# Attention steps of a fused mixer layer spaced evenly over the groups of the gate and spatial halves

### What does this kernel compute?

```python
mod = silu(c) @ w_ada + b_ada
shift, scale, gate = split(mod, 3)
h = rms_norm(x, norm_g) * (1 + scale) + shift
q, k, v, g_attn, u, v_s, g_sgu = split(h @ w_in, splits)     # w_in: 2048 x 5376
attn = sliding_window_sink_attention(q, k, v, sinks) * silu(g_attn)
       # 16 query heads of 64, 2 kv heads, window 128, in blocks of 128 queries
sgu = u * (tril(w_s) @ layer_norm(v_s) + b_s) * silu(g_sgu)   # chunks of 128 tokens, 8 groups
y = concat(attn, sgu) @ w_out                                # w_out: 2048 x 2048
return rms_norm(x + gate * y, final_g)
```

### What was edited?

The list of positions is replaced. Before, 10 steps stand in groups 20 to 26 at a distance of 0.7 group, 8 at the ends of groups 27 to 34, 10 in groups 35 to 42 at 0.78, and 7 at the ends of output groups 43 to 49. After, all 35 stand at a distance of 0.63 group from 20.5 on, the last at group 41, position 14. Groups 42 to 49 have no step. Two of the new positions (29 and 34) come out at 15.

```diff
-STEP_POS = [(int(20.5 + 0.7 * k), int((20.5 + 0.7 * k) % 1 * 16)) for k in range(10)]
-STEP_POS += [(VS0 + k, 15) for k in range(8)]
-STEP_POS += [(int(35.8 + 0.78 * k), int((35.8 + 0.78 * k) % 1 * 16)) for k in range(10)]
-STEP_POS += [(OUT0 + k, 15) for k in range(7)]
+STEP_POS = [(int(20.5 + 0.63 * k), int((20.5 + 0.63 * k) % 1 * 16)) for k in range(35)]
```

### What does the profiler show before the change?

The page is one execution under the profiler, slowest core; times in us unless marked ns, Lnnn a source line. Parts: engine busy times, 40 slices in busy tenths (PEclk is TensorE's granted clock), DMA queues, the critical chain, the costliest instruction groups (busy, mean ns, idle before and its releaser), DMA issues.

```text
span 587.3 us, 9173 instructions; the slowest of 8 cores (583.9 to 587.3 us)
## 1 busy us (share of the span) xinstructions
PE 508.4 (87%) x2953; PEld 244.2 (42%) x3002; DVE 278.0 (47%) x528; ACT 189.2 (32%) x542; POOL 128.6 (22%) x142
## 2 busy tenths in 40 slices
PE   0335689889999998999999999999996999999992
PEld 0333434344444465544444444444442444444440
DVE  1343311664101024446455556577678655855553
ACT  1566123000010114246553242355554253111121
POOL 5121200100000002100100221210002343577771
PEclk9999589999999998899999999999998999999997
DMA  8999999999999749999996479399943930553314
GB/s 218 225 261 236 161 155 159 153 156 158 157 156 138 101 63 148 202 151 160 158 155 88 48 111 129 42 152 161 158 62 112 175 145 2 215 214 145 145 71 143
DMA packets 61568, 85.05 MB, mean 145 GB/s; under 512 B 1274, under 2 KB 57682, under 8 KB 58196
## 3 DMA queue, kind: packets, MB, share of 16 engines
q0 software_dynamic: 55728, 55.58, 69.4%
q1 hardware_dynamic: 4612, 28.33, 13.7%
q10 hardware_dynamic: 1184, 0.57, 0.5%
HBM read 131.66 MB, written 8.39 MB: 238 GB/s over the span
## 4 chain that ended last, share of the span: by engine, by line
PE 70%; DMA 12%; DVE 7%; issue 5%; ACT 3%; POOL 2%; DVEq 0%; ACTq 0%; another core or an unknown queue 0%; POOLq 0%; SPq 0%
PE pp L841 68%; DMA ring<-w_ada 6%; DMA aT<-x 4%; DMA hTa<-ln_g 2%; PE pp L954 1%; ACT vn L463 1%; POOL hTa L441 1%; DVE hTa L592 1%; DVE aT L589 1%; DVE mrow L592 1%; ACT cacta L577 0%; ACT sb_P L541 0%; DVE pp L718 0%; DVE sb_lnst L787 0%; DVE gatea L592 0%
## 5 line engine op out<-in xcount | busy, mean ns | idle before, releaser
L841 PE MATMUL pp<-hTa,ring 128*128 128x512 bf16 x748 | 173.5, 385 | 11.2 <-DVE hTa L589 4.1
L841 PE MATMUL pp<-ring,aT 128*128 128x512 bf16 x499 | 114.2, 385 | 6.9 <-DVE mrow L592 6.1
L841 PEld LDWEIGHTS pp<-hTa,ring 128*128 128x128 bf16 x768 | 74.2, 99 | 103.6 <-issue 27.2
L841 PEld LDWEIGHTS pp<-ring,aT 128*128 128x128 bf16 x512 | 49.8, 99 | 65.9 <-issue 10.3
L532 ACT ACTIVATE sb_P<-sb_P,sb_rden 128x128 bf16<-128x128 bf16 x128 | 40.9, 390 | 98.1 <-DVE sb_rden L733 98.1
L841 PE MATMUL pp<-ring,hTa 128*128 128x512 bf16 x249 | 56.6, 379 | 0.8 <-issue 0.6
L541 ACT ACTIVATE sb_P<-pp,sb_nmax 128x129 bf16<-128x129 f32 x128 | 45.5, 370 | 30.5 <-DVE sb_nmax L726 30.5
L441 POOL TENSOR_TENSOR hTa<-hTa 128x512 f32<-128x512 f32 x31 | 50.9, 1660 | 13.8 <-DVE hTa L583 10.3
L577 ACT ACTIVATE cacta<-hTa 128x512 bf16<-128x512 f32 x32 | 20.2, 631 | 63.8 <-POOL hTa L441 61.3
L841 PEld LDWEIGHTS pp<-ring,hTa 128*128 128x128 bf16 x256 | 24.3, 98 | 31.6 <-issue 4.5
L862 PE MATMUL pp<-sb_ident,aT 128*128 128x128 bf16 x144 | 15.2, 289 | 24.1 <-DVE aT L589 24.1
(11 more groups left out here) (132 smaller groups left out, 545.7 us busy)
## 6 DMA issues: line engine op xcount, KB each, us to landing
ring<-w_ada POOLq DMA_DIRECT2D x9, 2048.0 KB, 34.8
ring<-w_in POOLq DMA_DIRECT2D x8, 2048.0 KB, 45.2
aT<-x SPq DMA_DIRECT2D x9, 1024.0 KB, 10.8
ring<-w_out POOLq DMA_DIRECT2D x4, 2048.0 KB, 25.3
hTa<-x SPq DMA_DIRECT2D x8, 1024.0 KB, 5.5
y<-hTa SPq DMA_DIRECT2D x7, 1024.0 KB, 4.1
vn<-w_ada POOLq DMA_DIRECT2D x3, 2048.0 KB, 46.6
aT<-w_in POOLq DMA_DIRECT2D x1, 2048.0 KB, 61.8
```

Of the source, the lines that this page charges most:

```text
L841: return e.matmul(out, lhsT=lhs, rhs=rhs, start=start, stop=stop)
```

### What were the times without the change?

| | before |
|---|---|
| time, median of 3 runs | 591.35 us (588.77 to 680.55) |
| the profiled execution's own time | 588.83 us |
| its span on the slowest core (cores: 583.9 to 587.3) | 587.3 us |
| TensorE busy (matmul) | 508.4 us, 87% |
| VectorE busy | 278.0 us, 47% |
| ScalarE busy | 189.2 us, 32% |
| GpSimd busy | 128.6 us, 22% |
| chain that ended last | TensorE 70%, DMA 12%, VectorE 7% |

### What did the forecast say?

The prediction took TensorE as the limit where the steps move, its matmuls running back to back. A gain of 6 us and 5 us of new waits summed to about -1 us: 588 us, range 580 to 597.

### Did it help?

The edit cost 2.2% of the run time.

The kernel after took 614.8 us as the median of four runs (602.7 to 624.1); in two of these the cores of one die ran at a lower clock, and the comparison leaves them out, like the run of 680.6 us of the kernel before. It gives a ratio of 1.0221, with a 95% interval of 1.0143 to 1.0300: 2.2% slower, about 13 us. The profiled execution took 605.9 us (588.8 before).

What follows compares the result with a forecast made beforehand.

Steps and rivals of the forecast that it cites:

- sum of what comes: Spatial-value groups: TensorE waits added by the closer steps, 5 us in all.
- the gain it counted on: Ahead of the output stage: 4.8 us of wait and 2.5 us of slow matmuls go, 1 us returns; about 6 us.
- the waits behind VectorE: Spatial-value groups: the next scores wait 1.3 us for exponentials behind the layer norm, in about four to five groups; 5 us.
- The wait for the last gate product: Start of the output stage: the first output group catches up with the last gate product, put at 1 us.
- the other side: VectorE's chain slips 2 us in each of sixteen groups, slow matmuls behind some waits: 607 us; slower by over 2%: 0.09.

### Why was the prediction wrong?

The prediction was 588 us (580 to 597) and a change within 2%; the kernel took 2.2% more (interval 1.4% to 3.0%), some 603 us. The step that failed is its sum of what comes, 5 us of waits in the groups with a layer norm and nothing anywhere else, where 12.6 us were measured. That is 7.6 us of a miss of some 14; another 3.6 us are missing from the gain it counted on (2.4 us in place of 6), and about 2 lie in the start-up.

In what follows, a group is 32 matmuls of 512 columns, in 16 positions; a step is one piece of attention that runs beside them, and 30/9 is group 30, position 9. The spatial values (groups 27 to 34) have a layer norm, the spatial gate (35 to 42) a tanh; groups 43 to 58 are the output stage. Groups go to two PSUM pairs in turn. A gate row is a short product of 16 matmuls in the middle of groups 23, 28, 30 and 33 that ScalarE copies out, and the mix are the 8 small matmuls of the spatial mixing, whose results VectorE reads in the mix addition.

**The main cause.** Between the first tanh of the gate half and the output stage the kernel needs 18.6 us more (217.8 against 199.2 us, medians of eight cores), and only 6.0 us of it are the steps that moved in. Most of the other 12.6 us is TensorE waiting for VectorE and ScalarE, 9 to 11 us where there had been 0.7; another 1.6 us on the median core are matmuls at the lower clock level behind such a wait, and about 1 us is not broken down. Of the waits, 6.4 to 7.7 us are for the masked probabilities of the step before. Steps now follow each other after 10 positions (20 matmuls, 4.5 us), and where a group begins between them or just ahead of the first, VectorE evacuates the ended group first (4.1 us with the layer norm) and finishes the step up to 1.9 us too late. With VectorE's order changed at three such places, and TensorE's untouched, the three largest of the waits (1.9, 1.8 and 1.7 us) were gone, 1.8 us came back at two others, and the stretch was 3.9 us shorter. And 2.5 us are one wait for a gate row that stood behind a step in ScalarE's list; with that step moved by one position the stretch was 4.7 us shorter, in a single run (3.0 us of waits, the rest slow matmuls). The two edits together would account for 8.6 of the 12.6 us; they were not tried in one kernel. Nothing of this shows in the busy times of VectorE, ScalarE and GpSimd, which are nearly the same in both kernels. It lies in the fixed order of the lists. The Trainium skill, in its page "PSUM — Partial Sum Buffer", section "Engine vs sequencer instructions", states that the queues of ScalarE, VectorE and GpSimd are strict FIFO. The trace agrees: the gate row, computed by 349.4 us, is evacuated at 354.9 us, behind all of the step's work.

**Step 1: the waits behind VectorE, put at 5 us.** The prediction added up one chain, from a group's end through the layer norm to the exponentials (7.65 us), and set it against 6.3 us until TensorE wants the next scores: 1.3 us of wait, in four to five of the groups with a layer norm. The mechanism was right; where it was applied was not, and its size was a little low. Behind layer norms there were three waits, 0.9, 0.3 and 1.9 us, 3.1 in all. Another 4.6 us (0.5, 1.8, 0.5 and 1.7) came in the spatial gate half, for which the sum had nothing: there VectorE evacuates with two operations of 1.2 and 1.3 us behind ScalarE's tanh, and steps at the start of a group stand behind that. Together 7.7 us, 6.4 on one core. The largest was 1.9 and not 1.3 us, since TensorE was at the step sooner than the 6.3 us allow (its scores would have been due 6.05 us after the layer norm began) and went on 0.3 us after it was released. TensorE also stops one place earlier than the prediction had it, at the front of the step, for the masked probabilities and not for the exponentials; but there both end together (probabilities at 401.7 us, needed from 400.1; exponentials at 402.4 us, scores at 402.7), so this changes nothing in the sum.

**Step 2: what the prediction left out.** The gate rows and the mix use the other PSUM pair in the middle of a group. The evenly spaced grid put a step at 30/9, the very position of a gate row: 2.5 us of wait for ScalarE, and there was 0.5 us at the mix of group 42. The prediction put both at nothing: it names VectorE's order (layer norm, mix addition), and neither ScalarE's nor the places where the other pair is used. With the steps at 0.78 group instead, and seven of them kept in the output stage, this kind of wait alone was 7.2 us, and the kernel was 1.1% slower than before, with hardly any wait for the probabilities (0.6 us). So what costs is where steps fall, besides how close they are: with the eight steps of the spatial values moved from the groups' ends to their middle, at a distance of one group, the stretch grew by 1.2 us only.

**Step 3: the gain ahead of the output stage, put at 6 us.** Before, TensorE waited 4.4 to 4.8 us ahead of the output stage for the mix addition, behind a step in VectorE's list, and the next 12 matmuls took twice their time. By itself the gain is right: with the last step of group 42 put behind the mix addition, and nothing else changed, the kernel took 584.4 us, 1.1% less, and the output stage 6.2 us less. In the full change only 2.4 us of it are left (8.4 us shorter, 6.0 of them the steps that moved out). The wait for the last gate product is 2.0 us where 1 was put down (0.9 with the single step moved, since that step of 1.2 us stands ahead of it there), the wait for the mixed values ahead of the eighth output group grew from 1.3 to 2.4 us or 3.1, and in the fastest cores that is all: 128.9 us, less 4.4 of waits, is 124.5, against 132.8 - 2.2 - 6.0 = 124.6 us. The median core has 1.7 us more, and slow matmuls behind these waits (11.5 us for 45 matmuls on one core, 9.9 on another). The prediction assumed that taking the steps out of the output stage changes nothing else. But with seven steps left in the output stage the wait for the mixed values was 1.3 us, also with no step in group 42, and 2.4 us or 3.1 without them: the steps had covered part of it. That the loads take the rest back was tested and fell: with the load of x set free the stage kept its 130.6 us, since most cores then waited 1.1 to 3.0 us for w_out.

**Step 4: the other side.** The prediction named the right direction (VectorE's chain slips by 2 us in each of sixteen groups, with slow matmuls behind some waits, 607 us) and gave a time over 2% longer a chance of 0.09. The chain slipped at seven places, by 0.3 to 1.9 us. VectorE was said to be nearly full at this density; that should have widened the range.

**What stays open.** About 2 us of the difference lie in the start-up, where both kernels do the same; there the cores of one kernel scatter from 245 to 253 us, and the runs do not tell it from chance. Which waits are followed by slow matmuls differs from core to core; what decides it was not tested. How fast the kernel would be with the same density and every step at a free place was not tried either.

### What carries over to other kernels?

Where several engines work through fixed lists and share one buffer, lay the side work out by what each list does between two of its pieces, and not by an even grid: add up, for each gap, the evacuations and row copies that stand between, and compare with the matmuls in it. Look in the timeline for the one wait that is large (here 4.8 us) and move the one piece that makes it; that alone brought 6 of the hoped-for us, without the 13 lost. And equal busy times say nothing about such a change.

### What did the runs show of the hardware?

Behind a wait of 1.9 us at 35/9 TensorE's granted clock fell to a mean of 0.71 in the next 5 us (0.47 us for a matmul of 512 columns in place of 0.22), on one core, while on another core a wait of the same length at the same place passed without it, and the fall came behind a later wait of 1.7 us (20 matmuls in 6.18 us). The stretch of the kernel after shows what each such place costs: on the core without slow matmuls it took 216.2 us, on the three with one place of them 217.8 us, on the three with two 219.2 to 219.4 us, so about 1.6 us each on top of the wait itself (the eighth core, 216.5 us, has one place and less wait). Where a wait went, its slow matmuls went too: with the wait at 35/9 removed none of the eight cores had them there (six had before), and with the gate row ahead of its step none had them there (three had before).
